# Layer norm between layers: separate mean and square sums, wide spreads, early root table, continuous weight slots

## What was changed

- The values' accumulator is summed by TensorE as soon as it is complete, into bank 3; the squares' sum goes to bank 6. VectorE computes the mean and its four diagonals before it waits for the squares' sum. Scaling of the squares' sum and subtraction are one instruction.
- Epsilon is the bias of the root (a column set once at the start). A root on constants is issued in the step of the last output tile, so its table is loaded there.
- Each spread is one 512-wide matmul in place of four 128-wide ones. The numbers of filling matmuls change: 11, 6 and 26 become 8, 3 + 5 and 16.
- The slot of a weight unit follows its running number over all layers. The splits of the next block's units 1 and 2 move from after the last tile into the steps of the last two output tiles; unit 3 stays after it.

```diff
@@ -222,17 +222,14 @@
 
             return COL[:, bass.ds(l * LAYER_COLS + c, 1)]
 
-        slot_uses = [len(range(s, LAYER_UNITS, SLOTS)) for s in range(SLOTS)]
-
-
         def unit(l, pos, i=0):
 
-            return (pos % SLOTS, l * LAYER_UNITS + pos + SLOTS * i,
-                    l * slot_uses[pos % SLOTS] + pos // SLOTS + 1 + i)
+            g = l * LAYER_UNITS + pos
+            return g % SLOTS, g + SLOTS * i, g // SLOTS + 1 + i
 
         def freed(l, pos, i=0):
 
-            return l * LAYER_UNITS + pos + SLOTS * i - (1 if pos < 2 else 3)
+            return l * LAYER_UNITS + pos + SLOTS * i - 3
 
         def step_done(l, s, i=0):
 
@@ -503,8 +500,8 @@
 
             def norm_end(n):
                 if n:
-                    act.wait_ge(S["st_v"], 4 * n)
-                    nc.scalar.activation(ST[:, 24:28], ST[:, 20:24], ACT.Sqrt).then_inc(S["st_sd"], 1)
+                    act.wait_ge(S["st_v"], 3 * n)
+                    nc.scalar.activation(ST[:, 24:28], ST[:, 20:24], ACT.Sqrt, bias=ST[:, 3:4]).then_inc(S["st_sd"], 1)
                 if n == 0:
                     act.wait_ge(S["cols_in"], 32)
                 for k in range(KT):
@@ -686,14 +683,15 @@
                     to_mix(l, n)
 
                 def out_stat(m, i=0):
-                    if m < KT - 1:
-                        split(l, T_OUT + m + 2, (0,), i)
+                    split(l, T_OUT + m + 2, (0,), i)
+                    if m == KT - 1:
+                        nc.scalar.activation(ST[:, 24:28], RC[:, 0:4], ACT.Sqrt, bias=ST[:, 3:4])
                     if m == 1:
                         stat_shift(l + 1)
                         stat_square(l + 1, 0)
                     if m >= 1:
                         stat_square(l + 1, m + 2 * i)
-                    if m < KT - 2:
+                    if m < KT - 1:
                         split(l, T_OUT + m + 2, (1,), i)
 
                 out_stat(0)
@@ -703,8 +701,7 @@
                     out_stat(3, i)
                 out_stat(KT - 2)
                 out_stat(KT - 1)
-                split(l, T_OUT + KT, (1,))
-                split(l, T_OUT + KT + 1)
+                split(l, T_OUT + KT + 1, (1,))
                 norm_end(l + 1)
 
             def head_split(l, u):
@@ -937,10 +934,11 @@
 
             for t in range(16):
                 V.memset(RC[:, t:t + 1], 1.0 / (t + 1))
+            dve.wait_ge(S["const_in"], 32)
+            V.memset(ST[:, 3:4], LN_EPS)
 
 
             posf, turns = T0, Y1
-            dve.wait_ge(S["const_in"], 32)
             n = 0
 
             def rot(ins):
@@ -1011,16 +1009,16 @@
 
             def norm_end(n):
 
-                dve.wait_ge(S["st_mm"], n)
-                TS(ST[:, 16:24], PS[3][:, 0:8], 1.0 / D, None, ALU.mult).then_inc(S["st_v"], 1)
-                dve.wait_ge(S["st_v"], 4 * n - 3)
-                TT(out=ST[:, 28:32], in0=ST[:, 16:20], in1=ST[:, 16:20], op=ALU.mult).then_inc(S["st_v"], 1)
-                dve.wait_ge(S["st_v"], 4 * n - 2)
-                TT(out=ST[:, 20:24], in0=ST[:, 20:24], in1=ST[:, 28:32], op=ALU.subtract).then_inc(S["st_v"], 1)
-                dve.wait_ge(S["st_v"], 4 * n - 1)
-                TS(ST[:, 20:24], ST[:, 20:24], LN_EPS, None, ALU.add).then_inc(S["st_v"], 1)
+                dve.wait_ge(S["mean_mm"], n)
+                TS(ST[:, 16:20], PS[3][:, 0:4], 1.0 / D, None, ALU.mult).then_inc(S["st_v"], 1)
+                dve.wait_ge(S["st_v"], 3 * n - 2)
                 for t in range(QB):
                     TS(DG[0][:, t, :], IDN[:, :], ST[:, 16 + t:17 + t], None, ALU.mult).then_inc(S["dg_m"], 1)
+                TT(out=ST[:, 28:32], in0=ST[:, 16:20], in1=ST[:, 16:20], op=ALU.mult).then_inc(S["st_v"], 1)
+                dve.wait_ge(S["st_v"], 3 * n - 1)
+                dve.wait_ge(S["st_mm"], n)
+                STT(out=ST[:, 20:24], in0=PS[6][:, 0:4], scalar=1.0 / D, in1=ST[:, 28:32], op0=ALU.mult,
+                    op1=ALU.subtract).then_inc(S["st_v"], 1)
                 dve.wait_ge(S["st_sd"], n)
                 V.reciprocal(ST[:, 28:32], ST[:, 24:28]).then_inc(S["st_ri"], 1)
                 dve.wait_ge(S["st_ri"], n)
@@ -1298,9 +1295,8 @@
                     out_tile(3, i)
                 out_tile(KT - 2)
                 out_tile(KT - 1)
-                split(l, T_OUT + KT, (1,))
                 norm_end(l + 1)
-                between = {0: lambda: split(l, T_OUT + KT + 1, (0,)), 4: lambda: split(l, T_OUT + KT + 1, (1,))}
+                between = {4: lambda: split(l, T_OUT + KT + 1, (1,))}
                 if l + 1 < DEPTH:
                     between.update({13: lambda: split(l + 1, 2, (0,)), 14: lambda: split(l + 1, 2, (1,))})
                 normalise(l + 1, between)
@@ -1613,19 +1609,19 @@
                     mm(PS[4][:, 0:P], IDN[:, :], IDN[:, :], start=True, stop=True)
 
             def norm_sums(n):
-                fill(11)
-                pe.wait_ge(S["sum2"], KT * n)
-                for a, acc in enumerate((A1, A2)):
+                fill(8)
+                for acc, total, bank, out in ((A1, S["sum1"], 3, S["mean_mm"]), (A2, S["sum2"], 6, S["st_mm"])):
+                    pe.wait_ge(total, KT * n)
                     for t in range(QB):
-                        last = mm(PS[3][:, QB * a + t:QB * a + t + 1], acc[:, t * P:(t + 1) * P], ONES[:, 0:1],
-                                  start=True, stop=True)
-                last.then_inc(S["st_mm"], 1)
-                fill(6)
+                        last = mm(PS[bank][:, t:t + 1], acc[:, t * P:(t + 1) * P], ONES[:, 0:1], start=True, stop=True)
+                    last.then_inc(out, 1)
+                fill(3)
                 for dg, s, bank, out in ((DG[0], S["dg_m"], 2, S["bc_m"]), (DG[1], S["dg_r"], 7, S["bc_r"])):
                     pe.wait_ge(s, QB * n)
-                    for t in range(QB):
-                        last = mm(PS[bank][:, t * P:(t + 1) * P], ONES[:, :], dg[:, t, :], start=True, stop=True)
-                    last.then_inc(out, 1)
+                    mm(PS[bank][:, :], ONES[:, :], dg[:, :, :].rearrange("p t n -> p (t n)"), start=True, stop=True)\
+                        .then_inc(out, 1)
+                    if bank == 2:
+                        fill(5)
 
             pe.wait_ge(S["pool_set"], 5)
             pe.wait_ge(xt_in[0], 32)
@@ -1888,7 +1884,7 @@
                         pe.wait_ge(S["out_ev"], KT * l + m - 1 + 2 * i)
                         tile(l, T_OUT + m, m % 2, order=MIX_ORDER, i=i, source=mix)
                 norm_sums(l + 1)
-                fill(26)
+                fill(16)
 
             def trans(hh, i):
```

More of the change, by code:

```diff
@@ L213, in build @@
                  "mix_hi mix_lo out_ev res "
-                 "sh_mm sh_b zero ct c_sq sum1 sum2 st_mm st_v st_sd st_ri dg_m dg_r bc_m bc_r sh_tot "
+                 "sh_mm sh_b zero ct c_sq sum1 sum2 mean_mm st_mm st_v st_sd st_ri dg_m dg_r bc_m bc_r sh_tot "
                  "n_sub n_mul n_x x_lo_s stored "
```

## The program it belongs to

```python
def layernorm(x, g, b):
    mu = jnp.mean(x, axis=-1, keepdims=True)
    var = jnp.mean(jnp.square(x - mu), axis=-1, keepdims=True)
    return (x - mu) * lax.rsqrt(var + LN_EPS) * g + b

def hybrid_layer(x, ...):
    proj = x @ w_in                 # 39 output tiles of 128 columns
    ...                             # attention, pooling, convolution
    out = mix @ w_out + b_out       # 16 output tiles of 128 columns
    return layernorm(DEEPNORM_ALPHA * x + out, ln_g, ln_b)

h = layernorm(x, emb_ln_g, emb_ln_b)
for l in range(2):
    h = hybrid_layer(h, ...)
# then second_block(h): rms_norm, two mixers, output projection, rms_norm
```

## Where the time went without the edit

| what | value |
|---|---|
| median time | 2504.43 us |
| profiled execution: time / span | 2505.22 us / 2503.5 us |
| TensorE busy | 2414.2 us (96%) |
| VectorE / ScalarE / GpSimd busy | 50% / 36% / 16% |
| share of TensorE in the chain of waits | 80% |
| mean granted clock | 0.986 |
| end of first layer: last matmul of the last output tile starts | 784.10 us |
| eviction of that tile, subtraction, sum of values, sum of squares | 0.69 us each |
| three high splits by ScalarE right after the last square | 786.51 us, 2.94 us together |
| first low split of them by VectorE | 787.58 us, 1.23 us |
| mean square, subtraction, addition of epsilon | 0.16, 0.16, 0.17 us |
| load of the root table / the root | 789.46 us, 1.28 us / 790.76 us, 0.20 us |
| reciprocal | 0.18 us |
| four diagonals of the mean / of the reciprocal root | 790.04 us, 0.87 us / 791.21 us, 0.88 us |
| spread mean added to the shift by VectorE | 793.08 us, 0.69 us |
| first subtraction by GpSimd / second | 793.85 us, 1.27 us / 795.08 us, 2.26 us |
| the 22 filling records ahead of the sums | 784.33 us, 2.62 us |

### Its profile

One profiled execution on the slowest core, in us unless ns is written; L12 is line 12 of the kernel. 1 busy time (PEld: TensorE's weight loads), 2 busy tenths in 40 slices (PEclk: granted clock), 3 DMA queues, 4 the chain that ended last, 5 costly groups with the idle time before them and its releaser, 6 DMA issues.

```text
span 2503.5 us, 31553 instructions
## 1 busy us (share of the span) xinstructions
PE 2414.2 (96%) x11534; PEld 1977.2 (79%) x11534; DVE 1259.9 (50%) x1794; ACT 890.3 (36%) x1344; POOL 396.5 (16%) x391
## 2 busy tenths in 40 slices
PE   4999999999999999999999999899999999999997
PEld 2888888788888788888788886688878888887886
DVE  8665543366446565444366546635245444444333
ACT  4522222365223522222365223322234444444221
POOL 6400000033003300000042003003002122222000
PEclk8999999999999999999999999999999999999999
DMA  4455554212221455553212222322222222223332
GB/s 141 149 182 169 183 177 133 77 60 67 93 92 67 156 185 170 175 184 126 83 52 68 92 92 101 126 93 93 100 93 68 76 79 80 75 75 100 127 101 75
DMA packets 78280, 277.69 MB, mean 111 GB/s; under 512 B 8832, under 2 KB 9088, under 8 KB 77824
## 3 DMA queue, kind: packets, MB, share of 16 engines
q1 hardware_dynamic: 61344, 213.29, 25.8%
q0 software_dynamic: 16864, 63.45, 7.6%
HBM read 268.31 MB, written 8.39 MB: 111 GB/s over the span
## 4 chain that ended last, share of the span: by engine, by line
PE 80%; issue 9%; DVE 5%; POOL 3%; ACT 2%; DMA 0%; DVEq 0%; ACTq 0%; SPq 0%; POOLq 0%
PE bank L322 25%; PE bank L324 25%; PE bank L323 25%; POOL sum L407 1%; DVE w_lo L317 1%; PE bank L1898 1%; DVE x_lo L1037 1%; POOL probs L394 1%; PE bank L1828 1%; ACT w_hi L294 0%; PE bank L1962 0%; PE bank L1679 0%; PE bank L1680 0%; DVE x_res L1598 0%; PE bank L1963 0%
## 5 line engine op out<-in xcount | busy, mean ns | idle before, releaser
L324 PE MATMUL bank<-x_hi,w_hi 128*128 128x512 f32 x2880 | 1125.6, 391 | 0.0
L323 PE MATMUL bank<-x_hi,w_lo 128*128 128x512 f32 x2880 | 1124.1, 390 | 0.0
L322 PE MATMUL bank<-x_lo,w_hi 128*128 128x512 f32 x2368 | 946.7, 400 | 30.7 <-DVE x_lo L1037 17.2
L317 DVE TENSOR_TENSOR w_lo<-w_raw,w_hi 128x1024 fp32r<-128x1024 f32 (+1 forms) x384 | 483.6, 1262 | 792.7 <-ACT w_hi L294 791.1
L294 ACT ACTIVATE w_hi<-w_raw 128x1024 fp32r<-128x1024 f32 x390 | 407.5, 1048 | 950.6 <-PE bank L324 926.9
L324 PEld LDWEIGHTS bank<-x_hi,w_hi 128*128 128x128 f32 x2880 | 542.0, 188 | 115.3
L323 PEld LDWEIGHTS bank<-x_hi,w_lo 128*128 128x128 f32 x2880 | 543.4, 189 | 107.8 <-issue 2.4
L322 PEld LDWEIGHTS bank<-x_lo,w_hi 128*128 128x128 f32 x2368 | 447.7, 189 | 124.6 <-issue 30.9
L322 PE MATMUL bank<-mix_lo,w_hi 128*128 128x512 f32 x640 | 252.8, 395 | 1.3 <-issue 1.0
L394 POOL TENSOR_SCALAR probs<-probs,stats 128x128 f32<-128x128 f32 (+3 forms) x128 | 138.6, 1089 | 672.7 <-DVE stats L1329 672.6
L322 PEld LDWEIGHTS bank<-mix_lo,w_hi 128*128 128x128 f32 x640 | 120.7, 189 | 27.2 <-issue 1.7
(11 more groups left out here) (304 smaller groups left out, 2268.9 us busy)
## 6 DMA issues: line engine op xcount, KB each, us to landing
w_raw<-stream SPq DMA_DIRECT2D x390, 512.0 KB, 3.5
ada_w<-wada POOLq DMA_DIRECT2D x96, 512.0 KB, 4.6
x_res<-xT SPq DMA_DIRECT2D x16, 256.0 KB, 5.5
x_res_spill<-x_res POOLq DMA_DIRECT2D x8, 512.0 KB, 7.5
x_res<-x_res_spill POOLq DMA_DIRECT2D x8, 512.0 KB, 7.5
outT<-x_res SPq DMA_DIRECT2D x16, 256.0 KB, 2.3
cond_b<-cond POOLq DMA_DIRECT2D x2, 1024.0 KB, 5.2
row_params<-rows POOLq DMA_DIRECT2D x1, 1536.0 KB, 7.5
```

Source lines behind the costliest of these rows:

```text
L317: nc.vector.tensor_tensor(out=WL[:, slot, :cols[n]], in0=RAW[:, slot, :cols[n]], in1=WH[:, slot, :cols[n]].bitcast(F32), op=ALU.subtract). ...
L322: nc.tensor.matmul(out, wh, xl, start=first, stop=False)
L323: nc.tensor.matmul(out, wl, xh, start=False, stop=False)
L324: return nc.tensor.matmul(out, wh, xh, start=False, stop=last)
```

## Expected

TensorE was taken to bound the kernel nearly everywhere except between the layers. There 3.5 us sooner per layer, less 0.3 us for the clock, gave 3.2 us, twice, 6.4 us: 2498.0 us, range 2494.5 to 2501.8.

## Measured

The changed kernel takes 2497.40 us (2495.72 to 2498.56, 9 runs), the kernel before, run beside it, 2504.43 us. One of the nine executions of the kernel before took 3454.01 us; it does not move the median. The span of the profiled execution is 2493.9 us against 2503.5 us.

A forecast was written before the change was run, and what follows sets the result against it.

The forecast's parts named there:

- The stretch between the layers sets the time: Between the layers TensorE's next matmuls wait for normalised tiles (30.7 us idle); an earlier normalisation moves the end nearly as much, twice.
- The arithmetic starts 1.5 us sooner because the mean's sum does not wait for the squares: In the norm, value sums take half of 1.95 us; mean near 787.8, where column arithmetic had started at 789.37.
- GpSimd starts 2.5 us sooner, and VectorE's first multiplication comes 3.5 us sooner: In each norm, GpSimd begins near 791.3, not 793.85; VectorE multiplies near 792.6, not 796.12: 3.5 us sooner per layer.
- The clock takes 0.3 us per norm: If TensorE's clock falls again, fillings and second spread end 0.8 us after GpSimd's first tile; 0.3 us off per layer.
- The way to the other side: the clock stays low into the first tiles: Fewer fillings keep the clock low into the first tiles' matmuls: 4 us more per layer, about 2506 us; no separate chance.
- The moved splits cost nothing where they went: The moved weight splits fall where VectorE and ScalarE wait for TensorE, and cost nothing.
- Root table and wide spreads: In the norm, variance, root and reciprocal follow until 789.7, with the table loaded and one ScalarE split ahead, not three.

## Review

### Why the prediction was right, and which term was mis-sized

The forecast was 2498.0 us and the measured time 2497.4 us. The steps, one by one:

- **The stretch between the layers sets the time.** Right, but not by the evidence it was given. The prediction took 30.7 us of TensorE's idle time, 17.2 us of it released by the low part of x, for waits between the layers. In fact 15.6 of the 17.2 us are one wait at 54 us, ahead of the first layer, and 1.6 us stand in the first norm; the change left both figures as they were. What shows the path is that the consumers moved. The change acted on two stretches of 40.2 and 34.3 us, from the last output tile's eviction to the norm's last multiplication. They became 2.5 and 3.5 us shorter, and behind them TensorE was free of waits 2.49 us sooner after the first norm and began the next block's products 3.55 us sooner after the second.
- **The arithmetic starts 1.5 us sooner because the mean's sum does not wait for the squares.** Right: the mean was scaled 3.28 us after the last eviction began instead of 4.85. With only this undone, the first multiplication came 1.15 and 2.5 us later than in the changed kernel, and the kernel took 2501.9 us.
- **GpSimd starts 2.5 us sooner, and VectorE's first multiplication comes 3.5 us sooner.** Right with TensorE at its upper clock, which the second norm had: 2.56 and 3.47 us. In the first norm it was 1.46 and 2.15 us.
- **The clock takes 0.3 us per norm.** This term was mis-sized. The prediction let the lower clock delay only the second spread, which would end 0.8 us after GpSimd's first tile. In fact it also met the first: the mean's spread took 1.91 us instead of 1.02 and began behind filling matmuls that were slow too, and the shift waited for it, 1.0 us. The second spread then ended 0.3 us after GpSimd's first tile. Together the lower clock cost 1.3 us in the norm that met it and nothing in the other, 0.65 us on average in that execution; with the sums made 128 columns wide the clock stayed up in both norms and the first multiplication came at 8.23 and 8.22 us. The sum was 6.4 us and the two norms of the profiled pair gave 6.0. The medians' 7.0 us is consistent with both, as the interval reaches from 4 to 9 us. That forecast and median lie only 0.6 us apart is partly luck: in the kernels that had only parts of the change, the gain of the median was between 1.4 us less and 1.8 us more than that of the two norms.
- **The way to the other side: the clock stays low into the first tiles.** It did not. From 792 to 810 us, over the first tiles and their matmuls, the granted clock was 1.00, with the fewer fillings too.
- **The moved splits cost nothing where they went.** Right: VectorE still waited 3.06 us for TensorE's last output tile after its split, so the splits before it were free.
- **Root table and wide spreads.** The prediction spoke of the table as a reason for the early root. It was not one: with one split ahead of the load on ScalarE instead of three, the load is in time anyway. With the early load left out and the spreads narrow again, the root started at the same 4.66 us and the kernel took 2495.9 us.

The main cause of the measured outcome: the first normalised tile is multiplied 2.15 and 3.47 us sooner, out of 11.60 us, because two things happen together. The mean is summed and spread while the squares are still on their way, and two weight splits no longer stand on VectorE between the sums and the first multiplication. Each alone gives a part. With the arithmetic alone the first multiplication stayed at 11.71 and 11.28 us and the kernel took 2502.2 us: VectorE began its split only when the second spread had arrived, at 9.7 and 10.1 us, and GpSimd's tile waited for it. The last multiplication still came 1.15 and 1.55 us sooner. With the splits alone the first multiplication came at 10.85 and 10.73 us, since GpSimd still waited for the shift until 9.5 and 9.4 us, the last one 0.85 and 0.93 us sooner, and the kernel took 2500.4 us. The whole change brought the last multiplication forward by 2.50 and 3.55 us.

The clock had a share in it. Both norms of the kernel before met the lower level. The first norm of the changed kernel did too and gained 2.15 us at the first multiplication; the second did not, and 1.3 of its 3.47 us are that. The number of filling matmuls was not changed alone: with the arithmetic alone the new numbers stood, with the splits alone the old ones.

What stays open is why the clock stayed up in one norm of the changed kernel and not in the other, and the size of the rest: the profiled execution gained 9.6 us, of which about 3.6 us came from stretches that do the same work; in the two examined, 1.5 and 1.6 us, the granted clock was higher, and why it was is not known.

### What to carry to other kernels

Where two engines must both deliver before the pipeline starts, here GpSimd's subtraction and VectorE's multiplier, shortening one exposes the other. Find what stands in front of each and move both. Work that has no deadline, such as the weight splits, belongs into a wait that is already there; VectorE waited 3.06 us for the last output tile. An idle total of a group belongs to no stretch until its waits are placed in time: 15.6 of 17.2 us stood ahead of the first layer. Look at the granted clock of a short stretch before sizing TensorE steps in it: the same matmul was 1.02 or 1.91 us.

### What the hardware showed that was not expected

- Sixteen records of one-column fp32 matmuls took 1.95 us and sixteen of 128 columns 2.05 us, so the wide form costs nearly nothing. With it, the granted clock stayed at 1.00 in both norms profiled; with the one-column form the lower level met the spreads in 10 of 12.
- Four 128-wide matmuls and one 512-wide take the same: 1.92 and 1.91 us at the lower clock, 1.06 and 1.02 us at the upper.
- A split on VectorE took 1.22 us alone and 2.12 us when it began 0.2 us into a subtraction of GpSimd; begun 0.2 us before one ended, it took 1.25 us. Two subtractions that met it took 3.49 and 3.48 us instead of 2.5.
- Two stretches in which both kernels do the same work differed by 1.5 and 1.6 us between the two profiled executions, and the granted clock differed with them (0.83 against 0.91, and 0.66 against 1.00), so a single profiled span is not the measure of a change of this size.
